# Decay gaps of a chunked state-space scan on ScalarE instead of VectorE, inside a hybrid decoder layer

## The chip, the cores and the metric

One core of a Trainium2 chip runs the whole layer in one launch. The metric is the device time of an execution in microseconds (us). TensorE (PE) multiplies matrices, VectorE (DVE) and ScalarE (ACT) work on tiles in SBUF and PSUM, GpSimd (POOL) and SyncE (SP) here mostly issue transfers. Each engine runs its own instructions in order and waits for others by semaphores.

## The reference

A hybrid layer on 256 tokens of width 1024, all in float32: sliding-window attention and a Mamba-2 scan side by side, cross-attention, then a mixture of 32 experts. The change is in the scan. Its part that matters, per head (32 heads in 4 groups, two chunks of 128 tokens):

```python
a_cum = jnp.cumsum(a, axis=-1)
seg = a_cum[..., :, None] - a_cum[..., None, :]
lmat = jnp.exp(jnp.where(causal, seg, -jnp.inf))
cb = jnp.einsum('bclgn,bcsgn->bgcls', cc, bc)
y_diag = jnp.einsum('bgcls,bgrcls,bcsgrp->bclgrp', cb, lmat, xdt)
```

`seg` holds the gaps: the running sum at the row's token minus that at the column's. `a` is negative, so a gap that counts is at most zero. After the scan, y gets a skip term, a gate and a norm, and goes into a projection.

## The kernel before

The dense part (all projections up to the router) takes the weights in 66 tiles of 512x512, numbered 0 to 65. For each tile SP loads `raw`, ACT makes the high part `w_hi` (L1004), DVE the low part `w_lo` (L1359), and PE multiplies hi and lo with activations held in the same way (L506). `raw` has two buffers, and SP loads a tile when the `w_lo` two tiles earlier is done. `w_hi` and `w_lo` have three, so the split runs three tiles ahead of PE. After the dense part the 32 experts stream 2 MB tiles through a ring of nine buffers (L845, L855), all issued by SP.

Around the tiles, `dense_stages` sets at which tile each small stage runs, and every engine runs its share of the stages of tile t after PE has done that tile, in a fixed order. For group g of the scan, with z the tile after the last of block x(g), the stages are, for chunks c = 0, 1: `gaps` at z+c, `masked` at z+1+c, `xt` at z+1, `state` at z+2, `y` at z+2+c. `yparts` of the group before falls at z+1 too, behind `gaps` of chunk 1, and `norm` two tiles later. On VectorE the order inside a tile is: stages, the work on the tile's result (`conv`, L1784), then the split. On ScalarE it is: work on the result, the split, then stages.

In the scan of one group and chunk:

- POOL has loaded `gm[c]`, the running sums of 8 heads along the free axis, the same in all partitions (128 x 8 x 128). `acum` holds the running sums with tokens on partitions.
- `gaps`: before, DVE does 8 instructions of 128x128 (L1515). For c = 1 it first waits until ACT has made `cte`, the exponential of the raw sums (L1099), because it overwrites `gm`. Then ACT takes the exponential of `gm[c]` in one instruction of 128x1024 (L1101).
- `masked`: DVE multiplies `cte` by C (L1525, c = 1 only) and `gm[c]` by `cbt` (L1527).
- `xt`: PE turns x, DVE scales it into `xdt` and `xdd` (L1500 to L1503).
- `y`: PE multiplies `gm[c]` with `xdt` (L633) and, for c = 1, `cte` with the state (L636). DVE reads the result into `yt` (L1538) and gates it (L1548).
- `yparts`: ACT makes the high parts of the gated y (L1109) and its square `ysq` (L1113), DVE adds the squares (L1569) and makes the low parts (L1576).

Further names: `zt` is the gate's Silu (L1249), `xt` on ACT the Silu of the convolution (L1219), `sc` the attention scores (L1061). `by_expert` (L1177) is a copy in the router. Waits of an engine for its own instruction, where one reads what the last wrote, go over semaphores too.

Of the kernel before, what the change touches and what calls it, by code (L numbers as in the profile page):

```python
# [13 lines left out]
ALU = mybir.AluOpType  # L14
ACT = mybir.ActivationFunctionType
# [13 lines left out]
GH = SH // SG  # L29
# [136 lines left out]
def layer(nc, A, out):  # L166

    ctx = ExitStack()
    with ctx:
# [3 lines left out]
        def place(name, shape, dt=F32, at=None):  # L173
            size = int(np.prod(shape[1:])) * (2 if dt == BF16 else 4)
            where = top[0] if at is None else at
            t = nc.alloc_sbuf_tensor_at(name, shape, dt, offset=where)
            if at is None:
                top[0] += -(-size // 32) * 32
            return t
# [24 lines left out]
        rows = place("rows", [P, NR])  # L204
# [3 lines left out]
        acum = place("acum", [P, NT, SH])  # L208
        ddt = place("ddt", [P, SH])
        tmp_at = top[0]  # L210
        tmp32 = place("tmp32", [P, 6, NT * SH])
# [48 lines left out]
        gm = [put(f"gm{c}", [P, GH, P]) for c in range(NT)]  # L260
# [65 lines left out]
        def S(name):  # L326
            if name not in sems:
                sems[name] = ctx.enter_context(nc.semaphore(name))
            return sems[name]
# [666 lines left out]
        def _(act):  # L996
            A_ = nc.scalar.activation
# [43 lines left out]
            def stage(what, arg):  # L1041
# [11 lines left out]
                elif what == "scores":  # L1053
# [4 lines left out]
                    for hd in range(2):  # L1058
                        for c, cols in ((1, slice(0, T)), (0, slice(T, T + P))):
                            i = m + 2 * c + hd  # L1060
# [25 lines left out]
                elif what == "state":  # L1086
                    g, = arg
# [5 lines left out]
                elif what == "gaps":  # L1093
                    g, c = arg
                    if c == 1:
                        act.wait_ge(S("rows1_loaded"), 16 * (g + 1))
                        if g:
                            act.wait_ge(S("y_made"), 2 * g)
                        A_(cte[:, :, :], gm[1][:, :, :], ACT.Exp).then_inc(S("ea_made"), 1)  # L1099
                    act.wait_ge(S("gaps_made"), 2 * g + c + 1)  # L1100
                    A_(gm[c][:, :, :], gm[c][:, :, :], ACT.Exp).then_inc(S("lmat_made"), 1)  # L1101
                elif what == "yparts":
                    g, = arg
                    act.wait_ge(S("yz_made"), g + 1)
# [2 lines left out]
                    for m in range(TK):  # L1107
                        c = V_SSMW + TK * g + m
                        res = A_(xts[:, 0, m, :], yt[:, m, :], ACT.Identity, scale=vecs[:, c:c + 1])  # L1109
# [4 lines left out]
                elif what == "norm":  # L1114
                    g, = arg
# [19 lines left out]
                elif what == "cross":  # L1135
                    for step, hh in CROSS_STEPS[arg[0]]:
                        par = hh % 2
                        if step == "cs":
# [5 lines left out]
                            for c in range(NT):  # L1144
                                i = 4 * par + c
# [67 lines left out]
            for t in range(TD):  # L1213
# [8 lines left out]
                for what, *rest in MIDDLE.get(t, []):  # L1222
                    stage(what, rest)
                act.wait_ge(S("pe_tiles"), t + 1)
                if t in POSTS:
# [6 lines left out]
                    elif kind == "q":  # L1232
                        for i in range(2):
                            res = A_(qt[:, TK * arg + 2 * i:TK * arg + 2 * i + 2, :], pair[i], ACT.Copy, scale=HD ** -0.5)
                        res.then_inc(freed, 1)
                    elif kind in CONV_TILE:
                        ct0 = CONV_TILE[kind] + (TK * arg if kind == "x" else 0)
                        for m in range(TK):
                            w3 = V_CONVW + 4 * (ct0 + m) + 3
                            b = V_CONVB + ct0 + m  # L1240
                            res = A_(conv[:, m, :], pair[m // 2][:, m % 2, :], ACT.Identity, bias=vecs[:, b:b + 1],
                                     scale=vecs[:, w3:w3 + 1])
                        res.then_inc(S("conv_first"), 1)
                        silu_next = (kind, arg, {"x": xt[arg % 2], "B": bt, "C": ct}[kind])
                    elif kind == "z":
                        if arg >= 3:
                            act.wait_ge(S("yz_made"), arg - 2)
                        for i in range(2):
                            res = A_(zt[arg % 3][:, 2 * i:2 * i + 2, :], pair[i], ACT.Silu)  # L1249
                        res.then_inc(freed, 1)  # L1250
                    elif kind == "so" and arg[0] == 0:
                        act.wait_ge(S("yrs_made"), 1)
                        for c in range(NT):
                            res = A_(ssm[:, c, TN * arg[1]:TN * arg[1] + TN], bank[pb + c][:, :], ACT.Copy,
                                     scale=stat[:, 16 + c:17 + c])
                        res.then_inc(freed, 1)
                    elif kind == "ao":
                        for c in range(NT):
                            res = A_(att[:, c, TN * arg:TN * arg + TN], bank[pb + c][:, :], ACT.Copy)
# [4 lines left out]
                    elif kind == "ck":  # L1264
                        for i in range(2):
                            res = A_(ckt[:, TK * arg + 2 * i:TK * arg + 2 * i + 2, :], pair[i], ACT.Copy)
                        res.then_inc(freed, 1)
                    elif kind == "cv":
                        for c in range(NT):
                            res = A_(cv[:, c, TN * arg:TN * arg + TN], bank[pb + c][:, :], ACT.Copy)  # L1270
                        res.then_inc(freed, 1)
                    elif kind == "cq":
                        for i in range(2):
                            res = A_(cqt[:, TK * arg + 2 * i:TK * arg + 2 * i + 2, :], pair[i], ACT.Copy,
                                     scale=CHD ** -0.5)
# [3 lines left out]
                for what, *rest in [s for s in now if s[0] == "pt"] + late:  # L1279
                    stage(what, rest)  # L1280
                split_dense(t + HL)
                for what, *rest in [s for s in now if s[0] != "pt" and s not in late]:
                    stage(what, rest)
# [64 lines left out]
        def _(dve):  # L1348
            V = nc.vector
# [44 lines left out]
            def stage(what, arg):  # L1394
                if what == "rates":
# [21 lines left out]
                    for c in range(NT):  # L1417
                        res = V.scalar_tensor_tensor(a_t[:, c, :], dts[:, c, :], -1.0, tmp32[:, 5, 0:SH],
                                                     ALU.mult, ALU.mult)
                    res.then_inc(S("a_made"), 1)  # L1420
                elif what == "decay":
# [7 lines left out]
                    use.next(4)  # L1429
                    dve.wait_ge(S("decay_made"), 1)  # L1430
                    ch.done(V.tensor_tensor(ddt[:, :], ddt[:, :], dts[:, 0, :], ALU.mult))
                elif what == "scores":
                    hp, = arg
                    par = hp % 2
# [22 lines left out]
                elif what == "probs":  # L1457
# [8 lines left out]
                    for hd in range(2):  # L1466
                        for c, cols in ((1, slice(0, T)), (0, slice(T, T + P))):
                            i = m + 12 + 2 * c + hd
                            res = V.tensor_scalar(sc[par][:, hd, cols], sc[par][:, hd, cols], stat[:, i:i + 1],
                                                  None, ALU.mult)  # L1470
# [19 lines left out]
                elif what == "xt":  # L1490
                    g, = arg
# [5 lines left out]
                    scale = lambda ap: ap.rearrange("p (h o) -> p h o", o=1).to_broadcast([P, GH, 64])  # L1497
# [9 lines left out]
                    use.next(5)  # L1507
                elif what == "gaps":
                    g, c = arg
                    dve.wait_ge(S(f"rows{c}_loaded"), 16 * (g + 1))  # L1510
                    if c == 1:
                        dve.wait_ge(S("ea_made"), g + 1)
                    for i in range(GH):
                        head = GH * g + i
                        res = V.tensor_scalar(gm[c][:, i, :], gm[c][:, i, :], acum[:, c, head:head + 1], 0.0,  # L1515
                                              ALU.subtract, ALU.min)
                    res.then_inc(S("gaps_made"), 1)
                elif what == "masked":
                    g, c = arg
                    if g == 0 and c == 0:  # L1520
# [8 lines left out]
                elif what == "y":  # L1529
                    g, c = arg  # L1530
# [5 lines left out]
                    for m in range(TK):  # L1536
                        col = V_SKIP + TK * g + m
                        res = V.scalar_tensor_tensor(yt[:, m, c * P:(c + 1) * P], xt[g % 2][:, m, c * P:(c + 1) * P],  # L1538
                                                     vecs[:, col:col + 1], bank[b][:, m * P:(m + 1) * P],
                                                     ALU.mult, ALU.add)  # L1540
# [13 lines left out]
                elif what == "norm":  # L1554
                    g, = arg
# [9 lines left out]
                elif what == "yparts":  # L1565
                    g, = arg
# [7 lines left out]
                    for m in range(TK):  # L1574
                        col = V_SSMW + TK * g + m
                        res = V.scalar_tensor_tensor(xts[:, 1, m, :], yt[:, m, :], vecs[:, col:col + 1],  # L1576
                                                     xts[:, 0, m, :].bitcast(F32), ALU.mult, ALU.subtract)
# [13 lines left out]
                elif what == "cross":  # L1591
                    for step, hh in CROSS_STEPS[arg[0]]:
                        par = hh % 2
                        if step == "cs":
# [11 lines left out]
                            for c in range(NT):  # L1606
                                res = V.tensor_scalar(csc[par][:, c, :], csc[par][:, c, :],
                                                      stat[:, 8 + 2 * par + c:9 + 2 * par + c], None, ALU.mult)
# [131 lines left out]
            for t in range(TD):  # L1740
                if t == TD - 1:
                    first_rows()
                for what, *rest in MIDDLE.get(t, []):
                    stage(what, rest)
                dve.wait_ge(S("pe_tiles"), t + 1)
                for what, *rest in stages_after(t, True):
                    stage(what, rest)
                if t in POSTS:
# [3 lines left out]
                    if kind == "kvdt":  # L1752
# [4 lines left out]
                        for c in range(NT):  # L1757
                            res = V.tensor_tensor(tmp32[:, 0, c * SH:(c + 1) * SH], bank[pb + c][:, 2 * KVD:2 * KVD + SH],
                                                  rows[:, R_DTB:R_DTB + SH], ALU.add)
# [6 lines left out]
                        for g, src in ((0, lo_), (1, hi_)):  # L1766
                            for odd, dst in ((0, lo_), (1, hi_)):
                                res = V.tensor_copy(kk2[dst, g, :], bank[4][src, 0:T])
# [4 lines left out]
                    elif kind in CONV_TILE:  # L1773
# [3 lines left out]
                        for tap in range(2, -1, -1):  # L1777
                            back_ = 3 - tap
                            for m in range(TK):
                                src = bank[pb + m // 2][:, (m % 2) * T:(m % 2) * T + T - back_]  # L1780
                                w = V_CONVW + 4 * (ct0 + m) + tap
                                if tap < 2:
                                    ch.wait(marks[m])
                                res = V.scalar_tensor_tensor(conv[:, m, back_:], src, vecs[:, w:w + 1],  # L1784
                                                             conv[:, m, back_:], ALU.mult, ALU.add)
# [4 lines left out]
                    elif kind == "so" and arg[0] > 0:  # L1790
                        for c in range(NT):
# [3 lines left out]
                            elif c == 0:  # L1795
                                wait_read(dve, "so", (arg[0] - 1, arg[1]))
                            res = V.scalar_tensor_tensor(ssm[:, c, cols], bank[pb + c][:, :],  # L1797
                                                         stat[:, 16 + 2 * arg[0] + c:17 + 2 * arg[0] + c],
                                                         ssm[:, c, cols], ALU.mult, ALU.add)
# [3 lines left out]
                    elif kind == "gate":  # L1803
# [8 lines left out]
                        for c in range(NT):  # L1812
                            w = bgate[:, D * b + TN * n:D * b + TN * n + TN]
                            res = V.tensor_tensor(sig[:, c, :], bank[pb + c][:, :], w, ALU.add)
# [7 lines left out]
                        else:  # L1822
# [4 lines left out]
                            res = V.tensor_tensor(att[:, :, cols], att[:, :, cols], sig[:, :, :], ALU.add)  # L1827
# [7 lines left out]
                    elif kind in ("o", "co"):  # L1835
                        cols = slice(TN * arg, TN * arg + TN)
                        for c in range(NT):
                            res = V.tensor_tensor(h[:, c, cols], bank[pb + c][:, :], h[:, c, cols], ALU.add)
# [3 lines left out]
                for what, *rest in stages_after(t, False):  # L1842
                    stage(what, rest)
# [68 lines left out]
            for c in range(NT):  # L1912
                dve.wait_ge(S("combined"), end * (2 * UNROLL) + 3 + c)
                for n in range(2):
                    cols = slice(n * TN, (n + 1) * TN)
                    res = V.tensor_tensor(h[:, c, cols], bank[6 + n if c == 0 else n][:, :], h[:, c, cols], ALU.add)
# [157 lines left out]
```

## Time and profile before

| | us |
|---|---|
| median of 3 runs (lowest, highest) | 1434.59 (1434.34, 1436.29) |
| the profiled execution, its own time | 1433.97 |
| its span in the profile | 1432.2 |
| PE busy, share of the span | 1345.2 (94%) |
| DVE busy | 534.0 (37%) |
| ACT busy | 382.5 (27%) |
| scan, first to last exponential of gaps | 139.6 to 248.0 |

The span starts with the first instruction of the profile. The three engines overlap, so their busy times don't add up, and a share of the whole span says little on a stage of 110 us. What a stage is worth has to be read from the waits and the order inside it.

### The profile page before, as it was taken

Reading aid. Unit: us, or ns where it says so; the run is one execution under the profiler, and the core shown is the slowest. Engines: PE = TensorE matmul, PEld = TensorE weight load, DVE = VectorE, ACT = ScalarE, POOL = GpSimd, SP = SyncE. Lnnn points to the kernel's source line nnn. Section 1 sums busy time; section 2 is a strip of 40 time slices with the busy share of each in tenths; the row PEclk is TensorE's granted clock in tenths of the full one; section 3 lists DMA queues with packets and bytes.
Section 4 is the critical chain, followed back from the end, with each engine's and each line's share of the span. In section 5 each row is a group of like instructions: output and inputs, shape, how many; then the busy total and the mean of one; then the engine's idle time right before and its main releaser. Section 6 shows DMA issues by size and latency. Waiting matters only on the chain.

```text
span 1432.2 us, 18157 instructions
## 1 busy us (share of the span) xinstructions
PE 1345.2 (94%) x7084; PEld 725.8 (51%) x7084; DVE 534.0 (37%) x973; ACT 382.5 (27%) x568; POOL 62.4 (4%) x124
## 2 busy tenths in 40 slices
PE   6999988899999999999999999999999999999996
PEld 6988977787898733333333333333333333333332
DVE  4777888657564332221221221212212121122212
ACT  5666666455464320110110110001000110001101
POOL 2000000000420000000000000000000000000000
PEclk9999999899999999999999999999999999999999
DMA  6533544445864889999999999999999999999995
GB/s 205 190 113 96 175 148 148 176 176 176 290 210 141 351 352 426 428 428 429 427 428 428 428 428 428 428 428 428 428 428 428 427 429 427 429 427 429 428 428 230
DMA packets 66873, 481.55 MB, mean 336 GB/s; under 512 B 5904, under 2 KB 7088, under 8 KB 42000
## 3 DMA queue, kind: packets, MB, share of 16 engines
q1 hardware_dynamic: 64704, 473.74, 80.9%
q0 software_dynamic: 2128, 7.24, 1.5%
q8 instruction: 29, 0.48, 0.1%
q14 instruction: 12, 0.10, 0.0%
HBM read 479.88 MB, written 1.08 MB: 336 GB/s over the span
## 4 chain that ended last, share of the span: by engine, by line
PE 52%; DMA 27%; DVE 2%; ACT 1%; issue 1%; SPq 0%; DVEq 0%; ACTq 0%
DMA ring<-in_w_dn 26%; PE bank L845 19%; PE bank L506 13%; PE bank L855 8%; PE bank L924 3%; PE bank L868 3%; PE bank L904 1%; PE bank L886 1%; PE bank L877 1%; PE bank L686 1%; PE bank L664 0%; DVE w_lo L1359 0%; DMA raw<-in_w_gate 0%; PE bank L895 0%; PE bank L913 0%
## 5 line engine op out<-in xcount | busy, mean ns | idle before, releaser
L845 PE MATMUL bank<-ring,xe 128*64 128x512 f32 x2048 | 446.5, 594 | 1.0 <-DVE xe L1879 0.9
L845 PEld LDWEIGHTS bank<-ring,xe 128*64 128x64 f32 x2048 | 144.4, 137 | 298.4 <-issue 282.3
L855 PE MATMUL bank<-ring,ae 128*64 128x512 f32 x1008 | 227.2, 596 | 34.2 <-DMA ring<-in_w_dn 34.2
L1873 DVE TENSOR_TENSOR h<-bank,h 128x512 f32<-128x512 f32 x124 | 79.9, 686 | 260.4 <-PE bank L924 260.4
L506 PE MATMUL bank<-xta,w_hi 128*128 128x256 f32 x912 | 173.6, 291 | 0.3 <-issue 0.3
L1359 DVE TENSOR_TENSOR w_lo<-raw,w_hi 128x2048 fp32r<-128x2048 f32 (+1 forms) x66 | 149.5, 2271 | 56.0 <-ACT w_hi L1004 55.7
L855 PEld LDWEIGHTS bank<-ring,ae 128*64 128x64 f32 x1008 | 72.8, 137 | 186.4 <-issue 146.6
L1861 DVE TENSOR_SCALAR gg<-bank 128x512 f32<-128x512 f32 x32 | 22.1, 692 | 376.6 <-PE bank L845 376.6
L506 PEld LDWEIGHTS bank<-xta,w_hi 128*128 128x128 f32 x912 | 144.4, 193 | 5.3 <-issue 4.4
L1004 ACT ACTIVATE w_hi<-raw 128x2048 fp32r<-128x2048 f32 (+1 forms) x66 | 124.7, 1895 | 77.4 <-DMA raw<-in_w_in 26.6
L1292 ACT ACTIVATE gs<-gg 128x512 f32<-128x512 f32 x32 | 20.2, 630 | 457.9 <-DVE gg L1861 457.9
L506 PE MATMUL bank<-xta,w_lo 128*128 128x256 f32 x456 | 130.4, 286 | 0.0
L506 PEld LDWEIGHTS bank<-xta,w_lo 128*128 128x128 f32 x456 | 87.7, 192 | 0.0
L1311 ACT ACTIVATE oex<-bank 128x512 f32<-128x512 f32 x32 | 19.1, 597 | 220.2 <-PE bank L855 213.6
L924 PE MATMUL bank<-oex,back 64*128 64x512 f32 x248 | 70.0, 640 | 3.7 <-DVE h L1873 0.7
L868 PE MATMUL bank<-u,sel 128*64 128x512 f32 x256 | 61.9, 604 | 0.1
L506 PE MATMUL bank<-w_hi,xtb 128*128 128x512 f32 x192 | 61.1, 399 | 0.0
L2020 POOL TENSOR_TENSOR bsg<-halves,pick 128x128 fp32r<-128x128 f32 x32 | 12.8, 399 | 928.9 <-PE bank L886 928.8
L1879 DVE TENSOR_TENSOR xe<-bank,vecs 128x512 f32<-128x512 f32 x32 | 22.1, 691 | 70.1 <-PE bank L877 70.1
L506 PE MATMUL bank<-w_hi,xta 128*128 128x512 f32 (+1 forms) x160 | 46.9, 377 | 1.2 <-DVE ssm L1797 1.2
L506 PE MATMUL bank<-w_hi,xts 128*128 128x512 f32 x128 | 42.8, 416 | 2.4 <-DVE conv L1784 2.3
L506 PEld LDWEIGHTS bank<-w_hi,xtb 128*128 128x128 f32 x192 | 35.8, 188 | 8.3
(305 smaller groups left out, 1256.7 us busy)
## 6 DMA issues: line engine op xcount, KB each, us to landing
ring<-in_w_gu SPq DMA_DIRECT2D x128, 2048.0 KB, 35.1
ring<-in_w_dn SPq DMA_DIRECT2D x63, 2048.0 KB, 36.6
raw<-in_w_in SPq DMA_DIRECT2D x24, 1024.0 KB, 5.1
raw<-in_w_ssm_o SPq DMA_DIRECT2D x8, 1024.0 KB, 5.0
raw<-in_w_gate SPq DMA_DIRECT2D x8, 1024.0 KB, 5.7
raw<-in_w_ckv SPq DMA_DIRECT2D x8, 1024.0 KB, 5.3
gm<-decay_rows POOLq DMA_DIRECT2D x8, 512.0 KB, 4.8
raw<-in_w_attn_o SPq DMA_DIRECT2D x4, 1024.0 KB, 5.1
```

Of the source, the lines that this page charges most:

```text
L506: res = mm(outp, a, b, start=first and n == 0 and j == 0, stop=last and n == len(pairs) - 1 and j == 2, skip_group_check=True)
L845: res = mm(bank[b][SLOTS * n:SLOTS * n + SLOTS, :], xe[:, 2 * k + kk, :], w[:, at:at + TN], start=False, stop=k == GU_TILES - 1 and kk == ...
L855: res = mm(bank[2][SLOTS * n:SLOTS * n + SLOTS, :], ae[:, 4 * q + kk, :], ring[m % RING][:, cols], start=False, stop=q == DN_TILES - 1 and ...
L868: res = mm(bank[4][SLOTS * n:SLOTS * n + SLOTS, :], sel[:, c, :], u2[:, c, TN * n:TN * n + TN], start=c == 0, stop=c == 1, skip_group_chec ...
L924: res = mm(bank[6 + n][:, :], back[r, c * P:(c + 1) * P], oex[r, :], start=True, stop=True)
L1004: return A_(hi, src, ACT.Copy)
L1292: A_(gs[:, :], gg[:, :], ACT.Silu, scale=ALPHA).then_inc(S("gate_silu"), 1)
L1311: A_(oex[:, :], bank[2][:, :], ACT.Copy).then_inc(S("oex_made"), 1)
L1359: V.tensor_tensor(w_lo[t % HL][:, :, 0:width], raw[t % RAW][:, :, 0:width], w_hi[t % HL][:, :, 0:width].bitcast(F32), ALU.subtract).then_i ...
L1861: V.tensor_scalar(gg[:, :], bank[0][:, :], LIMIT, None, ALU.min).then_inc(S("gate_clamped"), 1)
L1873: res = V.tensor_tensor(h[:, c, cols], bank[6 + n][:, :], h[:, c, cols], ALU.add)
L1879: V.tensor_tensor(xe[:, :, :].rearrange("p (n j) s -> p j n s", n=2), bank[4][:, :].rearrange("p (j n s) -> p j n s", n=2, s=SLOTS), ffn_s ...
```

## The change

The subtraction and the cap at zero move from DVE to ACT. ACT computes relu(acum - gm), which is the gap with its sign turned, with `acum` as a bias per partition, in 8 instructions of 128x128 for each group and chunk, and its exponential gets a scale of -1. ACT now waits for its own work (`ea_made`, `gaps_made`) where DVE and ACT handed over to one another, and a tiny memset on DVE signals that `acum` is made.

```diff
                         A_(cte[:, :, :], gm[1][:, :, :], ACT.Exp).then_inc(S("ea_made"), 1)
+                    else:
+                        act.wait_ge(S("rows0_loaded"), 16 * (g + 1))
+                        act.wait_ge(S("decay_rated"), 1)
+                    act.wait_ge(S("ea_made"), g + c)
+                    for i in range(GH):
+                        head = GH * g + i
+                        res = A_(gm[c][:, i, :], gm[c][:, i, :], ACT.Relu, scale=-1.0, bias=acum[:, c, head:head + 1])
+                    res.then_inc(S("gaps_made"), 1)
                     act.wait_ge(S("gaps_made"), 2 * g + c + 1)
-                    A_(gm[c][:, :, :], gm[c][:, :, :], ACT.Exp).then_inc(S("lmat_made"), 1)
+                    A_(gm[c][:, :, :], gm[c][:, :, :], ACT.Exp, scale=-1.0).then_inc(S("lmat_made"), 1)
...
                     ch.done(V.tensor_tensor(ddt[:, :], ddt[:, :], dts[:, 0, :], ALU.mult))
+                    V.memset(tmp32[:, 4, 32:33], 0.0).then_inc(S("decay_rated"), 1)
...
                 elif what == "gaps":
                     g, c = arg
-                    dve.wait_ge(S(f"rows{c}_loaded"), 16 * (g + 1))
-                    if c == 1:
-                        dve.wait_ge(S("ea_made"), g + 1)
-                    for i in range(GH):
-                        head = GH * g + i
-                        res = V.tensor_scalar(gm[c][:, i, :], gm[c][:, i, :], acum[:, c, head:head + 1], 0.0,
-                                              ALU.subtract, ALU.min)
-                    res.then_inc(S("gaps_made"), 1)
+                    pass
```

On ScalarE, group 1 of the scan (`gm_106` is `gm` of chunk 0, `gm_107` of chunk 1, `xt_87` the Silu of the group's convolution) stands before the change like this:

```order
L1219 ACTIVATE xt_87<-conv 128x1024
L1004 ACTIVATE w_hi_51<-raw_50 128x2048
L1101 ACT_TABLE_LOAD
L1101 ACTIVATE gm_106<-gm_106 128x1024
L1249 ACT_TABLE_LOAD
L1249 ACTIVATE zt_85<-bank 128x512 x2
L1004 ACTIVATE w_hi_53<-raw_49 128x2048
L1099 ACT_TABLE_LOAD
L1099 ACTIVATE cte<-gm_107 128x1024
L1101 ACTIVATE gm_107<-gm_107 128x1024
L1109 ACTIVATE xts<-yt,vecs 128x256 x4
L1113 ACTIVATE ysq<-yt 128x1024
```

The same stretch of ScalarE in the changed kernel, whose lines behind L1099 are numbered up to 8 higher:

```order
L1227 ACTIVATE xt_87<-conv 128x1024
L1004 ACTIVATE w_hi_51<-raw_50 128x2048
L1106 ACTIVATE gm_106<-gm_106,acum 128x128 x8
L1109 ACT_TABLE_LOAD
L1109 ACTIVATE gm_106<-gm_106 128x1024
L1257 ACT_TABLE_LOAD
L1257 ACTIVATE zt_85<-bank 128x512 x2
L1004 ACTIVATE w_hi_53<-raw_49 128x2048
L1099 ACT_TABLE_LOAD
L1099 ACTIVATE cte<-gm_107 128x1024
L1106 ACTIVATE gm_107<-gm_107,acum 128x128 x8
L1109 ACTIVATE gm_107<-gm_107 128x1024
```

Two blocks of eight came in, one between the split and the table load, one between `cte` and the exponential. The table loads are the same ones, 34 in the whole program before and after.

On VectorE, the same group before (`w_lo` are the splits, `cte` and `gm_107` the masked products of chunk 1):

```order
L1359 TENSOR_TENSOR w_lo_56<-raw_49,w_hi_55 128x2048
L1515 TENSOR_SCALAR gm_106<-gm_106,acum 128x128 x8
L1359 TENSOR_TENSOR w_lo_52<-raw_50,w_hi_51 128x2048
L1527 TENSOR_TENSOR gm_106<-gm_106,cbt 128x1024
L1500 TENSOR_TENSOR xdt<-bank,dts 128x512
L1501 TENSOR_TENSOR xdd<-bank,ddt 128x512
L1503 TENSOR_TENSOR xdt<-bank,dts 128x512
L1515 TENSOR_SCALAR gm_107<-gm_107,acum 128x128 x8
L1569 TENSOR_TENSOR ysq<-ysq 128x512
```

In the changed kernel the two L1515 rows are gone and nothing else on VectorE has changed its place; `ysq` follows straight on the three scalings of x. The order of PE and of POOL is the same row for row.

## Rows read from the trace of the kernel before

**Rows 1.** The page: GB/s moved in 40 slices of the span.

```profile
GB/s 205 190 113 96 175 148 148 176 176 176 290 210 141 351 352 426 428 428 429 427 428 428 428 428 428 428 428 428 428 428 428 427 429 427 429 427 429 428 428 230
```

**Rows 2.** The chain that ended last: start us, us, what.

```profile
259.06 1.15 DVE gm L1527
...
260.25 0.70 PE bank L633 x4
...
264.93 24.81 PE bank L506 x96
...
290.08 22.62 PE bank L506 x96
...
840.11 36.24 DMA ring<-in_w_dn
```

**Rows 3.** Waits of PE, 140 to 262 us: total, times, longest.

```profile
PE bank L633 <- DVE gm L1527: 11.7, 3, 5.1
```

**Rows 4.** Timeline of ACT in group 1: start us, us, [idle before <-releaser].

```profile
165.90 1.06 ACT L1219 ACTIVATE xt<-conv 128x1024 f32<-128x1024 f32 x1 [3.54 <-DVE conv L1784]
...
168.78 1.28 ACT L1101 ACT_TABLE_LOAD   x1
170.08 1.06 ACT L1101 ACTIVATE gm<-gm 128x1024 f32<-128x1024 f32 x1
...
176.65 1.06 ACT L1099 ACTIVATE cte<-gm 128x1024 f32<-128x1024 f32 x1
179.50 1.06 ACT L1101 ACTIVATE gm<-gm 128x1024 f32<-128x1024 f32 x1 [1.80 <-DVE gm L1515]
...
182.07 1.04 ACT L1113 ACTIVATE ysq<-yt 128x1024 f32<-128x1024 f32 x1
```

**Rows 5.** Timeline of DVE in group 1.

```profile
171.75 1.22 DVE L1527 TENSOR_TENSOR gm<-gm,cbt 128x1024 f32<-128x1024 f32 x1
...
183.22 0.69 DVE L1569 TENSOR_TENSOR ysq<-ysq 128x512 f32<-128x512 f32 x1 [3.75 <-ACT ysq L1113]
...
189.21 1.22 DVE L1527 TENSOR_TENSOR gm<-gm,cbt 128x1024 f32<-128x1024 f32 x1
```

**Rows 6.** Timeline of PE in group 1, y of chunk 0.

```profile
177.49 1.09 PE L633 MATMUL bank<-gm,xdt 128*64 128x128 f32 x16
```

**Rows 7.** One source line, the gaps: durations in ns, min/median/max.

```profile
L1515 DVE TENSOR_SCALAR gm<-gm,acum x64: 272/280/289, 137.9 to 247.7; 128x128 f32<-128x128 f32 x64
```

**Rows 8.** ACT by line and form: busy us, mean ns of one.

```profile
L1061 ACT ACTIVATE sc<-sc,stat 128x128 f32<-128x128 f32 x16 | 6.2, 388 | 0.0
...
L1177 ACT ACTIVATE by_expert<-bank 128x128 f32<-128x128 f32 x1 | 0.3, 277 | 0.5 <-PE bank L731 0.5
```

**Rows 9.** Timeline of ACT, one 128x128 exponential and what follows.

```profile
60.20 0.39 ACT L1061 ACTIVATE sc<-sc,stat 128x128 f32<-128x128 f32 x1
60.49 0.19 ACT L1061 ACTIVATION_READ_ACCUMULATOR sc<-sc,stat 128x1 f32 x1
```

**Rows 10.** Timeline of DVE in group 0, an instruction that waits for its forerunner.

```profile
154.29 1.11 DVE L1538 SCALAR_TENSOR_TENSOR yt<-xt,vecs,bank 128x128 f32<-128x128 f32 x4
155.50 0.69 DVE L1548 TENSOR_TENSOR yt<-yt,zt 128x512 f32<-128x512 f32 x1
```

**Rows 11.** Timeline of ACT in groups 2 and 3.

```profile
201.74 1.06 ACT L1219 ACTIVATE xt<-conv 128x1024 f32<-128x1024 f32 x1 [3.73 <-DVE conv L1784]
...
213.83 1.06 ACT L1101 ACTIVATE gm<-gm 128x1024 f32<-128x1024 f32 x1 [1.80 <-DVE gm L1515]
...
243.31 1.92 ACT L1004 ACTIVATE w_hi<-raw 128x2048 fp32r<-128x2048 f32 x1 [2.12 <-DMA raw<-in_w_ssm_o]
```

**Rows 12.** Timeline of ACT and of DVE at the end of group 0.

```profile
157.32 1.93 ACT L1241 ACTIVATE conv<-bank,vecs 128x256 f32<-128x256 f32 x4 [4.04 <-PE bank L506]
...
159.34 1.12 DVE L1538 SCALAR_TENSOR_TENSOR yt<-xt,vecs,bank 128x128 f32<-128x128 f32 x4 [0.95 <-PE bank L636]
```

**Rows 13.** One stretch: busy us (instructions) of each engine, PEclk, DMA share, GB/s.

```profile
265.00:270.00 5.00, 5.00 (x13) 3.90 (x14) 3.46 (x6) 1.49 (x2) 1.26 (x2) 0.53 0.93 328
```

## The prediction

> **What bounds the kernel now.** Read the chain that ended last first. Its last two thirds are the stream of expert weights, of which one piece of 36.24 us stands for ten alike [rows 2], and from the fifteenth slice of the page on the transfers run at 345 to 429 GB/s, at 426 or more from the sixteenth to the last but one [rows 1]. That stream is fixed in volume, so its end moves with its beginning, and its beginning hangs on tiles of the dense part. So the question is only by how much the dense part gets longer, and a delay there should come out at the end in full. I see no wait for anything at a fixed time behind the scan that could swallow it: from 264.93 on the chain runs through PE, two blocks of 96 products of 24.81 and 22.62 us one after the other [rows 2], with neither DVE nor ACT late.
>
> Inside the scan the chain goes through the vector engines. It reaches PE's y of chunk 1 in the last group at 260.25 from the masked product on DVE (L1527) that began at 259.06 [rows 2], and PE's own waits say that this happens three times, 11.7 us in all, the longest 5.1 [rows 3]. So once in each of groups 1, 2 and 3 PE stands still until DVE has masked `gm` of chunk 1. Next the reader should walk back from there in group 1. DVE masks at 189.21, and worked without a gap since the sum of `ysq` at 183.22, before which it sat idle for 3.75 us until ACT had `ysq` [rows 5]. ACT made `ysq` at 182.07 and from 165.90, when `conv` let it go, it had a single hole, the 1.80 us in which DVE made the gaps of chunk 1 [rows 4]. So between 165.9 and 183.1 ScalarE is the bound, and VectorE waits for it. That speaks for the path, not the busy shares, in which DVE is the fuller one. The same shape stands in group 2: ACT is released by `conv` at 201.74 and has the same hole of 1.80 before 213.83 [rows 11]. Group 3 differs in one thing: before the split at 243.31 ACT waits 2.12 us for a weight tile [rows 11], whose transfer was issued by a `w_lo` ahead of the gaps and so doesn't move against the group.
>
> **What the change does, part by part.** It removes 64 instructions of 128x128 from DVE, a median of 280 ns each [rows 7]. Those of chunk 0 stand where DVE later waits anyway; those of chunk 1 are the 1.80 hole. It adds 64 activations of 128x128 to ACT with a bias per partition.
>
> No rectified activation is in the trace. The nearest row is the exponential of the same size, in place, with a bias per partition: 388 ns [rows 8]. What follows it starts 0.29 us after it [rows 9], so eight of them should take 7 x 0.29 + 0.39 = 2.42 us. Two bounds: a plain copy of 128x128 without such a bias took 277 ns [rows 8], with the same overlap of 0.10 a pitch of 0.18 and a block of 7 x 0.18 + 0.28 = 1.54. Above, no overlap at all: 8 x 0.39 = 3.12. I take 2.42, as that row has the bias and the shape, and keep both ends. No end lies below nothing, because the block is pure addition on ACT.
>
> Chunk 0, group 1: the block goes in between the split and the table load at 168.78, which was followed at once by the exponential at 170.08 [rows 4]. ACT was never idle there, so all of it counts: 2.42 less the 0.10 by which it overlaps the split, 2.32. The table load can't hide under it, since it comes behind the eight on the same engine; no load is added by the change, as the order shows. Queued behind on ACT are `zt`, the next split and `cte`, and all of them end later by 2.32. On DVE the masked product of chunk 0 began at 171.75 [rows 5]; it will wait for its exponential until about 170.08 + 2.32 + 1.06 = 173.5. That lateness of 1.8 us PE should not see: the product and the three scalings of x take some 3.0 us, so they end by about 176.5, and PE's y of chunk 0 begins at 177.49 [rows 6].
>
> Chunk 1: `cte` ends at 176.65 + 1.06 = 177.71 and the exponential starts at 179.50, 1.79 later [rows 4]. Now ACT waits for its own `cte`, makes the block and waits for its own block. What waiting for one's own instruction costs, DVE shows: from the end of `yt` at 154.29 + 1.11 = 155.40 to 155.50, 0.10 [rows 10]. So 0.10 + 2.42 + 0.10 = 2.62 in place of 1.79, or 0.83 more. The handover saved is the smaller part, because the eight are slower on ACT.
>
> At this place the Trainium skill (ScalarE: Activation LUTs, "Rules for kernel authors") speaks against the change: it wants relu, add and multiply on VectorE, which it calls up to about three times faster per element, in bf16. The rows above have float32 and say 2.42 against the hole's some 1.6, half as much again and not three times.
>
> Sum. Groups 1 and 2: 2.32 + 0.83 = 3.15 each. Group 3: the wait of 2.12 covers chunk 0 but for 0.20, and with 0.83 it is 1.03. Group 0 I put at nothing, and the cover is thin: the same delay reaches ACT in front of `conv` at 157.32, where it had waited 4.04 us for PE, and DVE in front of `yt` at 159.34, where it had waited 0.95 [rows 12]. For DVE the lateness is about 0.8 to 0.9 there, because DVE no longer makes the gaps and catches up a little. If that cover is gone, what is missing adds one for one and is late at the next `conv`, which starts group 1. Total: 3.15 + 3.15 + 1.03 = 7.3. With the low block each of groups 1 and 2 gives 1.44 - 0.05 = 1.4 and group 3 nothing, 2.8 in all. With the high one it is 3.12 + 1.53 = 4.65 twice and 1.00 + 1.53 = 2.5, 11.8 in all.
>
> The profiled execution took 1433.97 (its span 1432.2), so it would take 1441.3. The median of the runs stands 0.6 above it, and I predict for the median 1441.9.
>
> One thing lies outside the sum: the clock of TensorE. After the last wait of the scan it was granted 0.53 of full speed between 265 and 270 us [rows 13], which is the lower of its two levels for nearly all of that stretch, and PE had stood still before. The 96 products from 264.93 took 2.2 us more than the next 96 [rows 2]. With PE idle for longer the slow stretch may become longer or fall elsewhere: 2.2 us either way.
>
> **The rivals.** (1) The blocks are hidden or cheap: ACT's share of the path is smaller than I read, or the rectified activation is near the low bound, and the time is that of before up to 1437.4. For it speaks that ACT is the less busy of the two over the whole span; against it the chain in which ACT has no hole but one.
>
> (2) The other side, faster: DVE is what decides, so that its gaps come off the path. Two blocks of about 1.6 us in three groups are 9.7 us, and the time 1424.9. This holds from the point at which ACT has `ysq` ready before DVE comes to it, and ACT would have to be 3.75 us earlier for that [rows 5], where the change makes it later. A gain short of this could only come from the clock.
>
> (3) More than the sum: cover in group 0 is gone, the blocks run without overlap, or the slow clock lasts longer: 7.3 + 2.2 gives 1444.1, and 11.8 gives 1446.4.
>
> (4) ACT takes three times what DVE does for a block: 8 x 0.62 = 4.9 us. Then a chunk 0 costs 4.8, a chunk 1 3.3, and the whole 8.1 + 8.1 + (2.7 + 3.3) = 22.2, or 1456.8. The exponential's 388 ns speak against it [rows 8]. This is what the Trainium skill's rule would come to, on the same page and section, were its factor true for float32.
>
> **How the numbers follow.** My forecast (1438.5 to 1443.5) has 0.70, (3) 0.15, (1) 0.10, (2) 0.03, (4) 0.02. The range leaves out (2), (4), and the part of (1) in which nothing changes: from the low block with half a clock effect off, 1436.5, to the high block, 1446.5. A measurement of this kernel can tell a change of 0.2% (2.9 us) from none. Of (1) about half ends below 1437.4, so: slower by more than 0.2% 0.92, within 0.05, faster 0.03.
>
> **What would show it.** In the profile after: eight activations with a mean of about 0.39 us and a block of 2.4; ACT busy up by 64 x 0.39 = 25 us and DVE down by 64 x 0.28 = 18; no idle time on ACT before the exponential of chunk 1, and DVE idle longer before `ysq`, by about 3.1 beyond 3.75 in group 1; PE's three waits for `gm` near 11.7 + 7.3 = 19 us in all; the distance from ACT's `xt` to `ysq` in group 1 grown from 16.2 to 19.3; group 3 without the wait for its weight tile. I would be wrong if DVE were late before `yt` in group 0, if PE's y of chunk 0 began to wait, if an activation with a bias took other than 0.39, or if the expert stream began later but ended the same.

## Result and profile after

The changed kernel took 1440.63 us (median of 6 runs, 1438.96 to 1443.02) against 1434.62 (6 runs, 1431.93 to 1436.29) for the kernel before: 6.0 us more, a ratio of 1.0043 with a 95% interval from 1.0030 to 1.0056, that is 4.3 to 8.0 us. The profiled execution has a span of 1439.5 us and took 1441.24.

TensorE's waits in the scan, 140 to 272 us, after the change (total, times, longest), against 11.7, 3 and 5.1 before [rows 3]:

```profile
PE bank L633 <- DVE gm L1529: 18.2, 3, 8.2
```

The three waits for the masked product are the same three, 6.5 us longer. ScalarE in group 1 (start us, us, idle before), the stretch of [rows 4]:

```profile
166.32 1.06 ACT L1227 ACTIVATE xt<-conv 128x1024 f32<-128x1024 f32 x1 [3.53 <-DVE conv L1786]
...
169.09 2.44 ACT L1106 ACTIVATE gm<-gm,acum 128x128 f32<-128x128 f32 x8
171.54 1.28 ACT L1109 ACT_TABLE_LOAD   x1
172.84 1.06 ACT L1109 ACTIVATE gm<-gm 128x1024 f32<-128x1024 f32 x1
...
179.42 1.06 ACT L1099 ACTIVATE cte<-gm 128x1024 f32<-128x1024 f32 x1
180.51 2.45 ACT L1106 ACTIVATE gm<-gm,acum 128x128 f32<-128x128 f32 x8
182.99 1.06 ACT L1109 ACTIVATE gm<-gm 128x1024 f32<-128x1024 f32 x1
...
185.56 1.04 ACT L1121 ACTIVATE ysq<-yt 128x1024 f32<-128x1024 f32 x1
```

The reader should see two blocks of 2.44 and 2.45 us, and that ScalarE has no hole from 166.32 to the end of `ysq`. From `xt` to `ysq` it takes 19.24 us, where it took 16.17. VectorE in group 1, the rows of [rows 5]:

```profile
174.00 1.23 DVE L1529 TENSOR_TENSOR gm<-gm,cbt 128x1024 f32<-128x1024 f32 x1 [2.43 <-ACT gm L1109]
...
186.70 0.69 DVE L1571 TENSOR_TENSOR ysq<-ysq 128x512 f32<-128x512 f32 x1 [9.67 <-ACT ysq L1121]
...
192.69 1.22 DVE L1529 TENSOR_TENSOR gm<-gm,cbt 128x1024 f32<-128x1024 f32 x1
```

It waits for ScalarE in both places, 2.43 and 9.67 us: the work taken from it became idle time. In the chain that ended last the last group arrives at TensorE so (start us, us):

```profile
266.43 1.15 DVE gm L1529
...
267.62 0.70 PE bank L633 x4
...
272.31 24.67 PE bank L506 x96
...
297.31 22.61 PE bank L506 x96
...
333.62 5.42 DMA raw<-in_w_gate
```

267.62 is 7.37 us later than the 260.25 of [rows 2], 297.31 is 7.23 later than 290.08, and the span ends 7.3 later. So nothing behind the scan swallowed the delay. Of the 7.37, 0.42 were there before the first changed instruction: ScalarE's first Silu for the scan (`xt` of group 0) starts at 134.33 before and at 134.75 after. In the nine further executions traced below it starts anywhere from 132.76 to 135.73, a scatter of 3 us that no edit made. A difference of two spans carries that scatter, and the next table counts from that Silu.

It was made from the timelines of ScalarE: for group 0 from its `xt` to that of group 1, for the others from `xt` to the `ysq` behind it, in us.

| kernel | group 0 | group 1 | group 2 | group 3 | first `xt` to last `ysq` |
|---|---|---|---|---|---|
| before | 31.57 | 16.17 | 14.65 | 14.59 | 116.20 |
| changed | 31.57 | 19.24 | 17.71 | 15.40 | 123.15 |
| chunk 0 alone | 31.62 | 18.51 | 17.10 | 15.56 | 121.89 |
| chunk 1 alone | 31.57 | 16.88 | 16.23 | 15.15 | 118.98 |
| chunk 0 twice | 33.90 | 21.71 | 20.45 | 17.89 | 133.31 |
| no bias | 31.57 | 17.74 | 16.64 | 14.27 | 119.34 |
| no gaps of chunk 0 | 31.57 | 16.21 | 14.65 | 14.53 | 116.27 |
| other buffer | 31.57 | 14.26 | 12.73 | 12.84 | 110.82 |
| other buffer, again | 31.57 | 14.26 | 13.93 | 12.88 | 111.97 |
| other buffer, late loads | 31.58 | 14.26 | 13.92 | 12.88 | 111.99 |
| late loads alone | 31.57 | 16.17 | 14.65 | 14.45 | 116.07 |

### The profile page after: what moved, and what is told of

It is laid out like the page before. It is cut to its first block, busy times and chain, and to the rows that moved or that the text cites. A ratio compares the mean times of both kernels' runs of the same rounds, so it can differ in the third digit from the quotient of the medians.

```text
span 1439.5 us, 18158 instructions
## 1 busy us (share of the span) xinstructions
PE 1346.5 (94%) x7084; PEld 728.0 (51%) x7084; DVE 523.4 (36%) x910; ACT 401.2 (28%) x632; POOL 61.6 (4%) x124
## 3 DMA queue, kind: packets, MB, share of 16 engines
HBM read 479.88 MB, written 1.08 MB: 334 GB/s over the span
## 4 chain that ended last, share of the span: by engine, by line
PE 52%; DMA 27%; DVE 2%; ACT 1%; issue 1%; SPq 0%; DVEq 0%; ACTq 0%
DMA ring<-in_w_dn 26%; PE bank L845 19%; PE bank L506 13%; PE bank L855 8%; PE bank L924 3%; PE bank L868 3%; PE bank L904 1%; PE bank L886 1%; PE bank L877 1%; PE bank L686 1%; PE bank L664 0%; DVE w_lo L1367 0%; DMA raw<-in_w_gate 0%; PE bank L895 0%; PE bank L913 0%
## 5 line engine op out<-in xcount | busy, mean ns | idle before, releaser
L1367 DVE TENSOR_TENSOR w_lo<-raw,w_hi 128x2048 fp32r<-128x2048 f32 (+1 forms) x66 | 152.3, 2311 | 59.9 <-ACT w_hi L1004 59.8
L1324 ACT ACTIVATE xg<-bank 128x512 f32<-128x512 f32 x32 | 19.2, 599 | 76.4 <-PE bank L868 76.4
```

Source lines behind the costliest of these rows:

```text
L1324: A_(xg[:, :], bank[4][:, :], ACT.Copy).then_inc(S("xg_made"), 1)
L1367: V.tensor_tensor(w_lo[t % HL][:, :, 0:width], raw[t % RAW][:, :, 0:width], w_hi[t % HL][:, :, 0:width].bitcast(F32), ALU.subtract).then_i ...
```

## The experiments

**One part alone.** Each of the two kernels moves the gaps of one chunk to ScalarE and leaves those of the other on VectorE. The core of the edit on VectorE, for the first:

```diff
                 elif what == "gaps":
                     g, c = arg
-                    pass
+                    if c != 0:
+                        dve.wait_ge(S(f"rows{c}_loaded"), 16 * (g + 1))
...
```

> Gaps of chunk 0 on ScalarE, those of chunk 1 on VectorE as before. My theory: a block of eight (2.44 us in the changed kernel) is pure addition on ScalarE, 2.34 us in each of groups 1 and 2, hidden in group 0, and in group 3 covered by the wait for a weight tile but for about 0.1. That is 4.8 us over the kernel before, 1439.4 us, with ScalarE idle for about 1.8 us before the exponential of chunk 1. Rival one, that the cost lies in ScalarE's waits for its own work in chunk 1: no change, 1434.6. Rival two, that the cost comes from the clock of TensorE after longer idle times: less than proportional, 2 us or so.

> Gaps of chunk 1 on ScalarE, those of chunk 0 on VectorE as before. My theory: 0.03 + 2.45 + 0.03 in place of a handover of 1.79 us, 0.72 more in each of groups 1 to 3, 2.2 us in all, 1436.8 us. With the kernel that moves chunk 0 alone the two sums add up to the 7 us of the full change. Rival (cost in the own waits of ScalarE in chunk 1): all of it here, 1441.

Chunk 0 alone: 1439.49 against 1433.96, ratio 1.0037 (1.0024 to 1.0051), 3.4 to 7.3 us more. Chunk 1 alone: 1435.19 against the same 1433.96, ratio 1.0013 (1.0004 to 1.0022), 0.6 to 3.2 us more. The medians add up to 6.8 us, and the rival that puts the cost into ScalarE's own waits falls: most of it is with chunk 0. In group 1, where nothing else interferes, the parts are 2.34 and 0.71, and the change has 3.07. Chunk 1 alone was forecast at 2.2 us and its median shows 1.2. Its trace shows 2.78 between the first Silu and the last `ysq`, and 2.77 from that Silu to the end of the span (1433.4 - 132.76 against 1432.2 - 134.33). The trace started 1.57 early, and the interval of the runs holds both figures.

In two places the parts alone cost more than I had said: chunk 1 alone 1.58 in group 2, chunk 0 alone 0.97 in group 3. So in the scan of the traces the parts do not add up: 5.69 and 2.78 make 8.5, where the change has 6.95. A reason stands in the timelines of ScalarE. Chunk 1 alone in group 2, then chunk 0 alone in group 3:

```profile
202.21 1.27 ACT L1263 ACTIVATE ssm<-bank,stat 128x512 f32<-128x512 f32 x2 [0.46 <-PE bank L506]
```

```profile
242.64 1.92 ACT L1004 ACTIVATE w_hi<-raw 128x2048 fp32r<-128x2048 f32 x1 [0.58 <-PE bank L506]
```

ScalarE waits for TensorE there, which it does neither before nor in the changed kernel. TensorE was granted half of full speed for longer. The stretches (PEclk is the third number from the right) from 190 us on of the kernel before and of chunk 1 alone:

```profile
190.00:195.00 5.00, 4.52 (x37) 4.19 (x38) 4.91 (x10) 1.72 (x1) 0.49 (x1) 0.54 0.51 192
195.00:200.00 5.00, 5.00 (x22) 4.04 (x22) 4.46 (x14) 2.96 (x4) 0.04 (x1) 1.00 0.87 292
```

```profile
190.00:195.00 5.00, 5.00 (x38) 4.57 (x35) 4.88 (x10) 2.78 (x2) 0.53 (x1) 0.50 0.41 139
195.00:200.00 5.00, 5.00 (x15) 3.89 (x15) 4.69 (x15) 1.90 (x3) 0.00 (x0) 0.61 0.86 305
```

With chunk 0 alone the clock is 0.50 and 0.57 in the two stretches from 230 us on, where the kernel before has 0.66 and 1.00 in the two from 225 us on. So the rival about the clock has a share, some tenths of a microsecond at a place, where TensorE came out late; it doesn't carry the sum. That the wait comes from the slower clock is read from these rows, and no run changed the clock alone.

**A second block.** In chunk 0 the eight rectified activations are followed by eight more.

```diff
+                    if c == 0:
+                        res.then_inc(S("once_made"), 1)
+                        act.wait_ge(S("once_made"), g + 1)
+                        for i in range(GH):
+                            head = GH * g + i
+                            res = A_(gm[c][:, i, :], gm[c][:, i, :], ACT.Relu, scale=1.0, bias=acum[:, c, head:head + 1])
                     res.then_inc(S("gaps_made"), 1)
```

> The changed kernel with a second block of eight rectified activations behind the first in chunk 0, on the same tile (so the gaps of chunk 0 have wrong values; the part left unlike the reference is the decay inside chunk 0). My theory: pure addition, 2.45 us in each of groups 1, 2 and 3, since the cover of group 3 is used up, and as much in group 0, where the wait of VectorE before yt (0.95 us before) has no cover left: 9.8 us over the changed kernel, 1451. If group 0 still hides it, 7.4 us, 1448.6. Rival (clock): about the changed kernel plus 2 to 4 us.

1449.09 against 1433.96, ratio 1.0108 (1.0093 to 1.0123), 13.3 to 17.6 us over the kernel before. Against the changed kernel the median is 8.5 higher, between the two figures I had given, 7.4 and 9.8; the two medians come from different groups of runs. The table decides: 2.33 more in group 0, 2.47, 2.74 and 2.49 in the others, 10.2 in all. Group 0, free with one block, pays for the second in full. In its VectorE timeline the cover is gone, as it was already in the changed kernel: there `yt` starts at 159.76, 0.04 after the split before it (157.43 + 2.29), where it had waited 0.95 [rows 12].

**The price of the bias.** The rectified activation without its bias operand.

```diff
-                        res = A_(gm[c][:, i, :], gm[c][:, i, :], ACT.Relu, scale=-1.0, bias=acum[:, c, head:head + 1])
+                        res = A_(gm[c][:, i, :], gm[c][:, i, :], ACT.Relu, scale=-1.0)
```

> The changed kernel with the bias of the eight rectified activations left out, so that the running sum at the row is not subtracted (that part of the computation is missing). My theory: the operand costs some 0.1 us per activation, which then takes about 0.29 with a pitch of 0.20, as the plain copy of 128x128 with 277 ns says; a block takes 1.7 us, adds 1.6 in groups 1 and 2 in chunk 0 and nothing in chunk 1 or in group 3: 3.1 us over the kernel before, 1437.7 us. If the bias is free, the time is that of the changed kernel, 1441.

1437.04 against 1433.96, ratio 1.0020 (1.0010 to 1.0031), 1.4 to 4.4 us. Durations of the line (ns, min/median/max) in the changed kernel and without bias:

```profile
L1106 ACT ACTIVATE gm<-gm,acum x64: 384/387/403, 138.3 to 254.9; 128x128 f32<-128x128 f32 x64
```

```profile
L1106 ACT ACTIVATE gm<-gm x64: 288/294/311, 136.7 to 249.6; 128x128 f32<-128x128 f32 x64
```

The operand costs 93 ns of 387, and the blocks shrink from 2.44 to 1.70. The scan grew by 3.14 us against the kernel before, and the sum said 3.1. That agreement is in part luck: groups 1 to 3 changed by 1.57, 1.99 and -0.32, where I had 1.6, 1.6 and nothing.

**VectorE's work taken away and not replaced.** In the kernel before, the gaps of chunk 0 are left out.

```diff
+                    if c == 0:
+                        V.memset(tmp32[:, 4, 32:33], 0.0).then_inc(S("gaps_made"), 1)
+                        return
                     for i in range(GH):
```

> The kernel before without the gaps of chunk 0 on VectorE (the subtraction and the cap of chunk 0 are left out; nothing takes their place). My theory: VectorE waits for ScalarE later in each group anyway, so nothing: 0.0 us, the time of before. Rival (VectorE decides, so that work taken from it comes off the path): 1.65 us less in each of groups 1 to 3, 4.9 us in all, 1429.

1433.58 against 1434.57, ratio 0.9994 (0.9984 to 1.0005). The scan took 116.27 us where it had taken 116.20. So what the change takes from VectorE in chunk 0 is worth nothing: the interval reaches 2.3 us down, and the rival had asked for 4.9. With it falls the case on the faster side.

**All gaps on VectorE, without the handover.** If ScalarE's hole of 1.80 us before the exponential of chunk 1 is on the path, the cure is to make the gaps into the other buffer and earlier: `cte` and `gm` of chunk 1 change their roles.

```diff
...
-                    if c == 1:
-                        dve.wait_ge(S("ea_made"), g + 1)
...
-                        res = V.tensor_scalar(gm[c][:, i, :], gm[c][:, i, :], acum[:, c, head:head + 1], 0.0,
-                                              ALU.subtract, ALU.min)
...
+                    for c in range(NT) if c == 0 else ():
+                        dve.wait_ge(S(f"rows{c}_loaded"), 16 * (g + 1))
+                        if c == 1 and g:
+                            dve.wait_ge(S("y_made"), 2 * g)
+                        lm = gm[0] if c == 0 else cte
+                        for i in range(GH):
+                            head = GH * g + i
+                            res = V.tensor_scalar(lm[:, i, :], gm[c][:, i, :], acum[:, c, head:head + 1], 0.0,
+                                                  ALU.subtract, ALU.min)
...
```

The other places that read or write `cte` and `gm` of chunk 1 (TensorE's y, ScalarE's exponentials, VectorE's masked products) follow the exchange.

> The kernel before, all gaps on VectorE, but those of chunk 1 are written to the other buffer (cte and gm of chunk 1 change their roles) and made right behind those of chunk 0, so that ScalarE never waits for them. My theory: the hole of 1.79 us in front of the exponential of chunk 1 goes, and with the overlap of 0.09 us between activations 1.88 us come off in each of groups 1 to 3: 5.6 us less than before, 1428.5 us. Rival (the waits of ScalarE were hidden, the added time of the change has another cause): no change, 1434.

1431.54 against 1434.57, ratio 0.9980 (0.9969 to 0.9990), 1.4 to 4.4 us less. ScalarE in group 1, where the second exponential now follows the first without a hole:

```profile
178.06 1.06 ACT L1100 ACTIVATE gm<-gm 128x1024 f32<-128x1024 f32 x1
179.02 1.04 ACT L1103 ACTIVATE cte<-cte 128x1024 f32<-128x1024 f32 x1
...
181.56 1.04 ACT L1115 ACTIVATE ysq<-yt 128x1024 f32<-128x1024 f32 x1
```

The groups are 1.91, 1.92 and 1.75 us shorter and the scan 5.4, near the 5.6 of the forecast. But the runs gained only 3.0, and the forecast of 1428.5 lies outside what they allow.

Nearly half of what the edit frees is not in that sum: it is TensorE's clock. In the kernel before, TensorE stood still for 3.93 us before the last y and was then granted 0.50 of full speed from 260 to 265 us and 0.53 from 265 to 270 [rows 13]:

```profile
260.25 0.70 PE L633 MATMUL bank<-gm,xdt 128*64 128x128 f32 x4 [3.93 <-DVE gm L1527]
```

```profile
260.00:265.00 5.00, 4.75 (x37) 4.42 (x38) 4.91 (x11) 1.91 (x1) 0.00 (x0) 0.50 0.49 188
```

With the other buffer it stands still for 0.70 us there and keeps full speed:

```profile
256.28 0.45 PE L633 MATMUL bank<-cte,xdt 128*64 128x128 f32 x4 [0.70 <-DVE cte L1533]
```

```profile
260.00:265.00 5.00, 5.00 (x23) 4.04 (x22) 4.47 (x11) 2.46 (x3) 1.26 (x2) 1.00 0.67 236
```

Behind its first 96 products after the scan TensorE makes four small ones that sum up `ysq`. They started 155.25 us after the first Silu before, and start after 145.54 here (289.58 - 134.33 and 281.27 - 135.73):

```profile
289.58 0.50 PE L644 MATMUL bank<-ones,ysq 128*128 128x1 f32 x4
```

```profile
281.27 0.50 PE L644 MATMUL bank<-ones,ysq 128*128 128x1 f32 x4
```

So TensorE was 9.7 us ahead at that point, 5.4 by the scan and the rest by the clock, and the span, counted from the same Silu, ended 4.5 us ahead. More than 5 us were lost behind it. The chain of this kernel behind the scan says where a part went:

```profile
260.27 6.31 DMA raw<-in_w_attn_o
...
270.93 5.78 DMA raw<-in_w_attn_o
```

Weight tiles are on the chain now, and TensorE, which comes for them sooner, waits 3.6 us for the low part of one. Its next 96 products then took 24.06 us at a clock that had fallen again, where the kernel before took 22.62 [rows 2]. POOL issues two loads beside the weight tiles:

```profile
262.30 0.72 POOL L2003 DMA_DIRECT2D memx<-in_mem  x1 [37.06 <-DVE yt L1554]
263.01 0.55 POOL L2004 DMA_DIRECT2D bgate<-in_b_gate  x1
```

**Those loads later.** Two kernels on one chip: the last one again, and the same with the two loads held back.

```diff
             pool.wait_ge(S("yz_made"), SG)
+            pool.wait_ge(S("pe_tiles"), 32)
             pool.dma_start(memx[:, :, :], A["mem"][0].rearrange("(c p) d -> p c d", p=P)).then_inc(S("mem_loaded"), 16)
+            pool.wait_ge(S("pe_tiles"), 34)
```

> The kernel with all gaps on VectorE and those of chunk 1 in the other buffer, once more, as the pair to the next one on the same chip. In its trace the scan became 5.4 us shorter, but TensorE then waited 3.6 us for a low part whose weight tile (w_attn_o) came late while the loads of mem and of the gate's bias ran beside it, so the runs showed only 3.0 us less. Expected here: again 3 us less than before, 1431.5.

> As the one above, with the load of mem held back until TensorE has done 32 tiles and that of the gate's bias until 34, so that neither runs beside the first weight tiles after the scan. My theory (the scan's gain is given back to that collision): the wait of TensorE behind the scan for a low part is gone and 1 to 2.4 us come back, 5 us less than before, 1429.5. Rival (the smaller gain of the runs is only the scatter of their start, or the tile would be late anyway, since two raw buffers bound the loads): the same time as the one above.

Again: 1431.38 against 1434.73, ratio 0.9972 (0.9962 to 0.9983). With the late loads: 1427.86, ratio 0.9945 (0.9932 to 0.9958), 6.0 to 9.8 us less than before and the fastest of all. TensorE's waits for low parts behind the scan, in the kernel again and in the one with late loads (total, times, longest):

```profile
PE bank L506 <- DVE w_lo L1361: 3.6, 1, 3.6
```

```profile
PE bank L506 <- DVE att L1827: 1.1, 1, 1.1
PE bank L506 <- DVE w_lo L1361: 1.0, 2, 0.6
```

The two waits of the second kernel make 2.1, so 1.5 us came back in waits. Most of the rest lies in the clock. One stretch of 5 us, first with the loads as they were, then with the late ones (products of TensorE in brackets):

```profile
285.00:290.00 5.00, 5.00 (x16) 3.94 (x15) 1.59 (x2) 0.73 (x1) 0.00 (x0) 0.66 0.89 320
```

```profile
285.00:290.00 5.00, 5.00 (x23) 4.02 (x22) 0.00 (x0) 0.23 (x1) 0.00 (x0) 1.00 1.00 390
```

After its wait of 3.65 us TensorE ran that stretch at 0.66 of full speed and did 16 products; after one of 0.59 it ran at full speed and did 23. The 7 products more are worth some 1.5 us, an estimate from 5.00 us for 23. I had forecast 1 to 2.4 us back, for the wait alone, and 1429.5. The runs gave 3.5 back, their interval leaves 1429.5 out, and the step that was missing is the clock.

Whether the loads alone bring this, on the kernel before:

> The kernel before with nothing changed but the load of mem held back until TensorE has done 32 tiles and that of the gate's bias until 34. In its trace TensorE did not wait for a low part behind the scan, so my theory says little or nothing: 0 to 1 us less than 1434.6. Rival (the late loads alone give the 3.5 us that they gave on top of the other buffer): 1431.

1433.93 against 1435.24, ratio 0.9993 (0.9983 to 1.0002). Alone they bring nothing that can be told, on top of the other buffer 3.5 us. In the trace of the kernel with the loads late and nothing else TensorE is granted half of full speed from 259 to 269 us, as before: the wait in the scan is still there. In the two traces of the pair group 2 took 13.93 and 13.92 instead of the 12.73 above, since ScalarE waited 1.08 us for TensorE: the next bound is already there.

## Why the prediction came out as it did

The mechanism was the one named: ScalarE carries the scan between `conv` and `ysq`, VectorE waits for it, and work put on ScalarE lengthens the whole. I had 7.3 us. The scan of the profiled execution grew by 6.95 and the runs by 6.0 (4.3 to 8.0).

- *A block of eight, 2.42 us, with 0.39 for one.* 2.44 and 2.45, with 0.387. The exponential of the same shape was the right neighbour; the plain copy of 277 ns is what remains without the bias (294).
- *Chunk 0, 2.32 in groups 1 and 2.* 2.34 with this part alone in group 1. TensorE's y of chunk 0 began at 177.92, where it had at 177.49 [rows 6]. That is the 0.42 by which the whole trace started late, so the late masked product cost it nothing.
- *Chunk 1, 0.83.* 0.72 in group 1 by the rows: `cte` ends at 180.48, the block starts at 180.51, and the exponential 0.03 after its end. The step that missed is the price of waiting for one's own instruction. I had taken 0.10 from VectorE, and ScalarE pays 0.03. VectorE's own price was read from one place, too: the same two instructions 5 us later, `yt` at 159.34 + 1.12 = 160.46 [rows 12] and its gate at 160.50, are 0.04 apart in the same trace. Together groups 1 and 2 grew by 3.07 and 3.06, not by 3.15.
- *Group 3, 1.03.* 0.81. The wait for the weight tile swallowed the block but for 0.11.
- *Group 0 nothing, thin cover.* Both came out: 31.57 and 31.57, with 0.04 us to spare, and 2.33 for a second block.
- *The delay reaches the end in full.* 7.37 at TensorE's last wait, 7.3 at the end.
- *The clock, 2.2 either way.* It took less. The 96 products took 24.67 where they had taken 24.81, though TensorE had stood longer. The clock stood at its lower level for some 10 us around the end of the scan in both traces, so this change moved the slow stretch and left its length. It had been worth more than the 2.2, as the y in front of the 96 products runs in it too, which only the other buffer showed.
- *What would show it.* ScalarE's busy time rose by 18.7 us (382.5 to 401.2), not by 25, and VectorE's fell by 10.6 (534.0 to 523.4), not by 18. I had multiplied by durations that overlap; eight blocks of 2.44 are 19.5 and of 1.65 are 13.2, and VectorE's 66 splits took 152.3 us after against 149.5 before, which is the rest of its figure. VectorE's wait for `ysq` grew by 5.9 and not by 3.1: the earlier wait for `cte` (3.05) and the time of the block itself (1.66) went into it as well, less the 1.8 by which VectorE was late behind the masked product of chunk 0. TensorE's waits came to 18.2, where I had said 19.
- *Small slips.* The low end of the wide range should be 1437.4 - 1.1 = 1436.3, not 1436.5, and the slowest slice from the fifteenth to the last but one moved 352 GB/s, not 345 [rows 1]. Nothing hangs on either.
- Of the rivals, *hidden or cheap* (up to 2.8 us) and *more than the sum* (9.5 us and up) lie outside the 4.3 to 8.0 of the runs, and *VectorE decides* fell with its gaps taken away. *ScalarE slower by a factor of three* falls by the 2.44 against VectorE's 1.65, half as much again in float32. That settles what the Trainium skill (ScalarE: Activation LUTs, "Rules for kernel authors") means for this shape: its advice to keep relu and add on VectorE holds, its factor for bf16 does not carry over.

## What to carry to other kernels

Moving work to the engine that is less busy over the span helps only if that engine isn't the one others wait for in that stage; here VectorE was the fuller one over the span and ScalarE the bound of the scan, and the idle time in front of VectorE's instructions said so. A short hole on the bounding engine, waiting for another's in-place update, is better closed by a second buffer and an earlier place than by taking the work over. And when a stage gets shorter, look at what the transfers behind it now run beside, and at TensorE's clock: here a shorter wait also kept it at full speed, and the tiles behind were wanted that much sooner.

## What the hardware showed unexpectedly

- An operand of 128x1 as bias costs ScalarE 93 ns on an activation of 387 ns, a quarter of it at 128 columns.
- Waiting for its own last instruction cost ScalarE 0.03 us behind `cte` and behind the block, and VectorE 0.10 in one place and 0.04 in another.
- After waits of 3.9 us (before, in the scan) and 3.65 us (other buffer, behind the scan) TensorE was granted 0.50 to 0.66 of full speed, after waits of 0.7 and 0.59 us in the same places 1.00.
- Identical instructions ahead of the scan start up to 3 us apart from one execution to the next (132.76 to 135.73), so differences of a few microseconds have to be read from a stage and not from a span.
